# Starting the expert stage slot by slot in a two-layer decoder trunk with PEER channel mixers

### What does this kernel compute?

```python
def peer_ffn(xn, w_query, sub_keys, peer_u, peer_v):
    ...
    sk = jnp.einsum('thcd,ckd->thck', q, sub_keys).astype(jnp.float32)
    top_s, top_i = lax.top_k(sk, PEER_TOPK)
    cand_s = top_s[:, :, 0, :, None] + top_s[:, :, 1, None, :]
    cand_i = top_i[:, :, 0, :, None] * PEER_KEYS + top_i[:, :, 1, None, :]
    ...
    best_s, best_pos = lax.top_k(cand_s, PEER_TOPK)
    idx = jnp.take_along_axis(cand_i, best_pos, axis=-1)
    gate = jax.nn.softmax(best_s, axis=-1)
    ...
        h = jnp.einsum('thkd,td->thk', peer_u[ib], xb).astype(jnp.float32)
        a = (gb * jax.nn.gelu(h, approximate=False)).astype(xb.dtype)
        return jnp.einsum('thk,thkd->td', a, peer_v[ib])
...
def hybrid_layer(x, ...):
    z = rms_norm(x, norm1_g) @ w_in
    y_a, y_b, y_c, y_d = ...   # four mixers on column groups of z
    x = x + y @ w_out          # y: the four, each with a norm per head
    x = x + peer_ffn(rms_norm(x, norm2_g), w_query, sub_keys, peer_u, peer_v)
```

### What does the change do?

The first 48 slots (before: 40, in ten chunks of four) are handled one at a time, with a point for the second tile's work ahead of every slot on all four of the engines that compute. The second tile's projections, attention pieces and the routing of heads 1 to 3 are cut into smaller pieces and put at these points, in a new order (the values' projection and query blocks come earlier). Routing the first head makes its first eight indices from an 8 x 8 block of candidates and completes the lists of 16 afterwards. Buffer 3 is free after `z 1 6` in place of the values' projection, buffers 3 and 4 change places, and buffer 6 and the late ones join at other slots. The two rooms of held query weights are swapped, and the first of these loads is issued after `z 1 12`. The calculation and the bytes moved are the same. The diff, cut to its core (VectorE's and ScalarE's further pieces follow the same pattern):

```diff
-    jobs += z(1, 4, 5, 6, 7) + [act("zs", 1), act("v", 1)] + zb(1) + z(1, 8) + s(4) + s(5)
-    jobs += [ring("qa", 2), ring("qa", 3)] + z(1, 9) + [act("sk", 0, 1)] + z(1, 10)
-    jobs += [act("t", 4)] + s(6) + z(1, 11, 12)
-    jobs += [act("t", 5)] + s(7) + [act("o", 4)] + z(1, 13, 14)
-    jobs += [act("t", 6), act("o", 5), act("qa", 4), act("qa", 5)]
-    jobs += [act("t", 7), act("o", 6), act("sk", 0, 2), act("pool", 1, 0), act("pool", 1, 1)]
-    jobs += [act("o", 7)]
-    jobs += [act("ys", 1), act("qa", 6), act("qa", 7)]
-    jobs += yb(1) + [act("sk", 0, 3)]
-    jobs += [dve("oy", 1, 0), dve("oy", 1, 1)] + xT("x2T", 1)
-    jobs += [act("q", 8), act("q", 9)]
-    jobs += [act("sk", 0, 4)] + [act("qb", i) for i in range(8)]
+    jobs += z(1, 4, 5) + [act("v", 1)] + z(1, 6, 7, 8)
+    jobs += [act("zs", 1)] + z(1, 9, 10) + zb(1) + [ring("qa", 2), ring("qa", 3), act("sk", 0, 1)] + s(4) + s(5)
+    jobs += z(1, 11, 12, 13, 14) + [act("qa", 4), act("qa", 5), act("t", 4)] + s(6) + [act("t", 5)] + s(7)
+    jobs += [act("o", 4), act("sk", 0, 2), act("o", 5), act("t", 6), act("o", 6), act("t", 7), act("o", 7)]
+    jobs += [act("qa", 6), act("qa", 7), act("sk", 0, 3), act("pool", 1, 0), act("pool", 1, 1), act("ys", 1)]
+    jobs += yb(1) + [dve("oy", 1, 0), dve("oy", 1, 1)] + xT("x2T", 1)
+    jobs += [act("q", 8), act("q", 9), act("sk", 0, 4)] + [act("qb", i) for i in range(8)]
...
-AHEAD_OF_KEYS = 13
-TAIL = [13] * AHEAD_OF_KEYS + [8, 8, 2] * (HEADS - HELD_Q // 2) + [3] * 4
+BEATS = 48
+TAIL = [8, 8] + [8, 8, 2] * (HEADS - HELD_Q // 2) + [3] * 4
...
-LATE_SLOTS = {9 * CH: (8,), 10 * CH: (9, 10), 12 * CH: (Q_SLOT,)}
+LATE_SLOTS = {9: (6,), 43: (8,), 47: (9, 10), 57: (Q_SLOT,)}
...
-    order, table = list(range(WO)), []
+    order, table = [0, 1, 2, 4, 3, 5], []
...
-SINGLE = {c for c in range(10)} | {NBLK * CHUNKS - 1}
+SINGLE = {c for c in range(BEATS // CH)} | {NBLK * CHUNKS - 1}
...
-        held_room = [scores_room, x_room, blocks(gather[:, Q_SLOT, :])]
+        held_room = [x_room, scores_room, blocks(gather[:, Q_SLOT, :])]
...
+            behind = 0 if m else BEATS // CH
             if m == 0:
-                apart |= set(range(AHEAD_OF_KEYS + 1))
-            for c in range(CHUNKS):
+                apart |= {0, 1}
+                for _ in range(BEATS):
+                    next(first)
+                    next(peer)
+            for c in range(behind, CHUNKS):
                 if not slices_first:
                     next(peer)
                 begun, before_chunk = ran, spent
-                while (ran < len(slices) and spent * (CHUNKS - 2) < (c + 1) * total
+                while (ran < len(slices) and spent * (CHUNKS - 2 - behind) < (c - behind + 1) * total
...
             ready(sp, 0, ("z", 1, 12))
+            sp.dma_start(held_room[0], wall_d[0, (NZ + NV + 8 + 4) // 2]).then_inc(s_wheld[0], 16)
+            ready(sp, 0, ("z", 1, 14))
             sp.dma_start(held_room[1], wall_d[0, (NZ + NV + 8 + 6) // 2]).then_inc(s_wheld[1], 16)
-            ready(sp, 0, ("z", 1, 14))
...
-                            ready(pool, 0, [("z", 1, 1), ("z", 1, 3), ("z", 1, 5), ("v", 1), ("v", 1),
+                            ready(pool, 0, [("z", 1, 1), ("z", 1, 3), ("z", 1, 5), ("z", 1, 6), ("v", 1),
                                             ("z", 1, 8), ("z", 1, 10)][SLOT[n]])
...
-            z(1, 4, 5, 6, 7)
+            z(1, 4, 5)
+            values(1)
+            z(1, 6, 7, 8)
+            yield
+
+            yield
             z_sums(1)
-            values(1)
+            yield
+            z(1, 9)
+            yield
+            z(1, 10)
+            yield
             z_spreads(1)
-            z(1, 8)
+            query("qa", 2)
+            yield
+            query("qa", 3)
+            yield
+            key_scores(0, 1)
             done(pe, 0, ("zb", 1, 3))
             scores_of(4)
             scores_of(5)
-            query("qa", 2)
-            query("qa", 3)
-            z(1, 9)
-            key_scores(0, 1)
-            z(1, 10)
-            yield
-
+            yield
+            for i in (11, 12, 13, 14):
+                z(1, i)
+                yield
+            yield
+            query("qa", 4)
+            yield
+            query("qa", 5)
+            yield
             turned(4)
             scores_of(6)
-            z(1, 11, 12)
             yield
             turned(5)
             scores_of(7)
+            yield
             out_of(4)
...
+        def own_diagonal(act, n):
+
+            c, j = divmod(n, CH)
+            k = c % 4 * CH + j
+            if n % TOPK == 0:
+                act.wait_ge(s_gate, n // TOPK + 1)
+            act.wait_ge(s_hone, CH * singles(c) + j + 1)
+            nc.scalar.activation(gel[:, c % 2, j:j + 1], hdot[:, c % 3, j:j + 1], ACT.Gelu).then_inc(s_gl, 1)
+            act.wait_ge(s_gl, gelus(c) + j + 1)
+            nc.scalar.activation(amp[:, c % 2, j:j + 1], gel[:, c % 2, j:j + 1], ACT.Copy,
+                                 scale=gate[:, c // 4 % 2, k:k + 1]).then_inc(s_a, 1)
+            act.wait_ge(s_a, n + 1)
+            if n >= NDIAG:
+                act.wait_ge(s_yc, n - NDIAG + 1)
+            nc.scalar.activation(diag[:, n % NDIAG, :], ident64, ACT.Copy, scale=amp[:, c % 2, j:j + 1]).then_inc(s_dg, 1)
...
                 if cg in SINGLE:
-                    apart_diagonals(act, cg)
+                    for n in range(cg * CH, (cg + 1) * CH):
+                        own_diagonal(act, n)
+                        if n < BEATS:
+                            yield
+                    if cg * CH < BEATS:
+                        continue
                 else:
...
+            def route_in_steps(head):
+
+
+                key_side(dve, 0, head, 0)
+                yield
+                key_side(dve, 0, head, 1)
+                candidates(dve)
+                yield
+                best_experts(dve, head)
+                yield
+                expert_numbers(dve, head)
+                yield
 
...
             second_factor(0)
-            route_keys(dve, 0, 0)
-            route_first_experts(dve)
+            route_first(dve)
+            yield
+
+            yield
+            route_gate(dve, 0, 0)
+            yield
+            yield
             reciprocal_root(("zs", 1), 2, tile[1])
+            yield
+            yield
             normalise_z(1)
+            yield
+            yield
+            yield from route_in_steps(1)
             biases(4)
             biases(5)
-            route_gate(dve, 0, 0)
+            yield
+            pool_tile(1, 0)
+            yield
+            route_gate(dve, 0, 1)
             attention_weights(4)
             yield
-
             attention_weights(5)
+            yield
             biases(6)
-            pool_tile(1, 0)
+            yield
+            biases(7)
             yield
             attention_weights(6)
-            biases(7)
+            yield
             pool_tile(1, 1)
             yield
             attention_weights(7)
+            yield
+            yield from route_in_steps(2)
             conv_taps(1, 0)
             conv_gate(1, 0)
             yield
             conv_taps(1, 1)
             conv_gate(1, 1)
             yield
...
+        def route_first(dve):
+
+
+            vals, spare = (c[:, :, :].rearrange("p a b -> p (a b)") for c in (cand, cand2))
+            block = spare[:, 0:64]
+            for c in range(2):
+                done(dve, 0, ("ska", c))
+                chain(dve, V.max(top_v[:, c, 0:8], scores[:, 0, c, :]))
+                chain(dve, V.max_index(top_i[:, c, 0:8], top_v[:, c, 0:8], scores[:, 0, c, :]))
+            chain(dve, V.tensor_tensor(block.rearrange("p (a b) -> p a b", a=8),
+                                       top_v[:, 0, 0:8].unsqueeze(2).to_broadcast([P, 8, 8]),
+                                       top_v[:, 1, 0:8].unsqueeze(1).to_broadcast([P, 8, 8]), ALU.add))
+            chain(dve, V.max(best_v[:, 0:8], block))
+            chain(dve, V.max_index(best_p[:, 0:8], best_v[:, 0:8], block))
+            first_indices(dve, 0, 8, 3)
+            for c in range(2):
+                chain(dve, V.match_replace(sc2[:, c, :], top_v[:, c, 0:8], scores[:, 0, c, :], -BIG))
+                chain(dve, V.max(top_v[:, c, 8:16], sc2[:, c, :]))
+                chain(dve, V.max_index(top_i[:, c, 8:16], top_v[:, c, 8:16], sc2[:, c, :]))
+            chain(dve, V.tensor_tensor(cand[:, :, :], top_v[:, 0, :].unsqueeze(2).to_broadcast([P, TOPK, TOPK]),
+                                       top_v[:, 1, :].unsqueeze(1).to_broadcast([P, TOPK, TOPK]), ALU.add))
+            chain(dve, V.match_replace(spare, best_v[:, 0:8], vals, -BIG))
+            chain(dve, V.max(best_v[:, 8:16], spare))
+            chain(dve, V.max_index(best_p[:, 8:16], best_v[:, 8:16], spare))
+            first_indices(dve, 8, TOPK, 4)
+
+        def first_indices(dve, at, keys, bits):
+
+
+            ks, shape = slice(at, at + 8), [P, 2, 8, keys]
```

(202 more changed lines are left out.)

83 lines of the change are left out of this document (31 added, 52 removed).

### Where does the old version spend its time?

How to read it: one execution, slowest core, us unless ns; L and a number is a source line. 1 busy time by engine, 2 the same in 40 slices (tenths; PEclk the granted TensorE clock), 3 DMA queues, 4 the chain that set the end, 5 groups by cost and what they waited for, 6 DMA issues and landing times.

```text
span 2875.2 us, 37298 instructions
## 1 busy us (share of the span) xinstructions
PE 2053.7 (71%) x13064; PEld 1032.7 (36%) x13064; DVE 2020.5 (70%) x4504; ACT 1638.6 (57%) x4467; POOL 1224.1 (43%) x1028
## 2 busy tenths in 40 slices
PE   8988698777968776677776877668777555555555
PEld 7645364345624342243332533224343111111111
DVE  4776668887576788866667678876656766677665
ACT  4445567865455678645546567764545545555454
POOL 0243443543344444544444344454444444444443
PEclk9989899889979898898888989888888777777777
DMA  6699999999999999999999999999999999999998
GB/s 261 234 390 409 421 421 421 419 413 421 421 420 421 421 421 419 415 421 421 421 420 410 421 421 418 404 412 421 421 421 421 421 421 419 419 420 419 420 419 337
DMA packets 161883, 1171.15 MB, mean 407 GB/s; under 512 B 17952, under 2 KB 18208, under 8 KB 19872
## 3 DMA queue, kind: packets, MB, share of 16 engines
q0 software_dynamic: 147456, 1073.81, 90.3%
q1 hardware_dynamic: 14240, 94.97, 8.0%
HBM read 1166.61 MB, written 2.10 MB: 406 GB/s over the span
## 4 chain that ended last, share of the span: by engine, by line
DMA 52%; PE 21%; DVE 17%; ACT 8%; issue 2%; POOL 0%; ACTq 0%; DVEq 0%; SPq 0%
DMA gather<-experts,idx 52%; PE ysum L1121 10%; DVE gather L2120 7%; PE bank L673 6%; ACT amp L1531 3%; DVE gather L2118 3%; ACT L1521 3%; ACT diag L1536 1%; PE bank L931 1%; ACT gel L1521 1%; PE bank L830 1%; DVE sd L1624 0%; DVE shared L1670 0%; DVE scratch L2047 0%; DVE scratch L2051 0%
## 5 line engine op out<-in xcount | busy, mean ns | idle before, releaser
L605 POOL DMA_INDIRECT gather<-experts,idx x1024 | 1223.9, 1195 | 1629.1 <-PE ysum L1121 1333.4
L1121 PE MATMUL ysum<-gather,diag 64*64 64x512 f32 x8192 | 1222.5, 747 | 727.9 <-ACT diag L1536 720.0
L2120 DVE CUSTOM_DVE_ANT_0 gather<-gather,xc 128x1024 f32<-128x1024 f32 x534 | 649.0, 1224 | 469.9 <-DMA gather<-experts,idx 467.9
L1121 PEld LDWEIGHTS ysum<-gather,diag 64*64 64x64 f32 x8192 | 356.0, 167 | 1498.8 <-ACT diag L1536 926.5
L2118 DVE TENSOR_TENSOR gather<-gather,xc 128x1024 f32<-128x1024 f32 x490 | 586.4, 1222 | 215.2 <-DMA gather<-experts,idx 213.5
L1517 ACT ACTIVATE gather<-gather 128x1024 f32<-128x1024 f32 x490 | 515.6, 1053 | 321.2 <-DVE gather L2118 319.9
L673 PE MATMUL bank<-xnT,w 128*128 128x256 f32 (+1 forms) x1680 | 374.3, 378 | 0.0
L673 PEld LDWEIGHTS bank<-xnT,w 128*128 128x128 f32 x1680 | 306.9, 191 | 74.0 <-issue 35.2
L1521 ACT ACTIVATE gel<-hdot 128x4 f32<-128x4 f32 x245 | 50.3, 205 | 473.5 <-DVE hdot L2120 472.0
L1536 ACT ACTIVATE diag<-cc,amp 128x64 f32<-128x64 f32 x980 | 257.1, 333 | 0.0
L1521 ACT ACT_TABLE_LOAD x108 | 138.6, 1283 | 190.2 <-DVE hdot L2120 189.9
(11 more groups left out here) (199 smaller groups left out, 1745.4 us busy)
## 6 DMA issues: line engine op xcount, KB each, us to landing
w<-weights SPq DMA_DIRECT2D x68, 1024.0 KB, 9.2
gather<-experts,idx POOLq DMA_INDIRECT x1024, 16.7
gather<-weights SPq DMA_DIRECT2D x12, 1024.0 KB, 18.1
x<-weights SPq DMA_DIRECT2D x2, 1024.0 KB, 14.0
scores<-weights SPq DMA_DIRECT2D x2, 1024.0 KB, 17.2
y_out<-x SPq DMA_DIRECT2D x4, 512.0 KB
x<-x_in SPq DMA_DIRECT2D x2, 512.0 KB, 6.0
g2b<-g_rows SPq DMA_DIRECT2D x2, 512.0 KB, 18.2
```

What stands on the lines that cost most here:

```text
L605: pool.indirect_dma_start(gather[:, SLOT[n], :], None, uv_d[m // 2], bass.IndirectOffsetOnAxis(ap=idx[:, g % 2, k:k + 1], axis=0)).then_in ...
L1121: mm = nc.tensor.matmul(ysum[outs, q * 512:(q + 1) * 512], diag[toks, n % NDIAG, :], gather[toks, SLOT[n], DM + hf * 512:DM + (hf + 1) * 512],
L2120: e = V.tensor_tensor_reduce(out=gather[:, SLOT[n], 0:DM], in0=gather[:, SLOT[n], 0:DM], in1=xc[:, :], scale=1.0, scalar=0.0, op0=ALU.mult ...
```

### What were the times without the change?

| | before |
|---|---|
| time, median of 3 runs | 2876.72 us (2875.16 to 2880.81) |
| profiled execution, its own time / span | 2877.28 us / 2875.2 us |
| DMA moved, mean rate | 1171.15 MB, 407 GB/s |
| of that, expert gathers (1024) | 1073.81 MB |
| busy share TensorE / VectorE / ScalarE / GpSimd | 71% / 70% / 57% / 43% |
| chain that ended last, by kind | DMA 52%, TensorE 21%, VectorE 17%, ScalarE 8%, issue 2% |

### What happened to the run time?

The edit hardly moved the run time (+0.19%).

| | before | after |
|---|---|---|
| time, median of 16 runs each | 2876.12 us (2873.15 to 2880.81) | 2882.07 us (2879.59 to 2884.32) |
| ratio to before | | 1.0019, 95% interval 1.0012 to 1.0026 |
| span of the profiled execution | 2875.2 us | 2880.1 us |

What follows compares the result with a forecast made beforehand. The prediction took DMA to bound the kernel almost everywhere. Closing about half of some 15 us of early holes (7 us) and starting the stream 3 us earlier summed to 10 us less: 2867 us, range 2856 to 2878.

Steps and rivals of the forecast that it cites:

- the kernel is bound by DMA: Almost everywhere; from 250 us on DMA is fully busy at 421 GB/s, so gains lie between the first gather and 250 us.
- about half of 15 us of holes: Between the first gather and 250 us: single slots, earlier free buffers and an earlier load win 7 us.
- stand 9.1 us for the held query weights: TensorE before its next projection: said to wait 9.1 us, to be eased by issuing the load two projections earlier.
- the first gather goes out 3 us sooner: Routing before the first index: less VectorE work, some 1.9 us and about 1 us, starts the stream 3 us earlier.
- no engine is full between 150 and 300 us: The argument against new holes from 48 rigid beats: no engine is full in those windows.
- strongest risk: 150 to 300 us: each engine's longest piece holds up every slot, new holes of 10 us or more, 2886 us; slower 0.12.
- the dismissal: 150 to 300 us: new holes of 10 us or more were argued against because no engine is full there.

### Why was the forecast wrong: the holes it closed were there, the ones it opened were dismissed?

The forecast was 2867 us, 10 us less; measured were 2882.07 against 2876.12 us, 0.19% more. A slot is one gathered expert row for each of 128 tokens, a piece is a part of the second tile's mixer work that an engine does between slots, and a hole is the time by which the DMA engines fell short of 421 GB/s. Point by point:

- **That the kernel is bound by DMA and the change can win or lose only before 250 us: right.** The holes of the first 288 us are 66.6 us before and 70.8 us after, 4.2 of the 4.9 us by which the spans (2875.2 and 2880.1 us) differ.
- **That the change closes about half of 15 us of holes: right in kind, and too small for the early ones.** Between 90 and 145 us the holes went from 13.8 to 2.9 us. Handling the slots singly is most of it: with four pieces and four slots in turn, the changed kernel had 9.7 us of early holes. One reading in this term was wrong: the forecast let TensorE stand 9.1 us for the held query weights. That was the length of the transfer; TensorE did other work during most of it and stood 2.9 us. The change did remove that wait.
- **That the first gather goes out 3 us sooner: right (3.8 us, 89.5 in place of 93.3 us). That this is worth 3 us: wrong.** With the shorter routing of the first head alone the first gather was issued 3.5 us sooner, and the kernel took 2875.57 us, a ratio of 0.9999 (0.9990 to 1.0008). GpSimd waited 6.7 in place of 3.7 us for the buffer that still held the values' weights. The term was added as if a stream that starts sooner ends sooner; what set the stream's pace there was when buffers came free.
- **That no engine is full between 150 and 300 us and so 48 rigid beats (one piece, then one slot, in a fixed order) open no holes: wrong, and this is the step that turned the sign.** The forecast had named holes of 10 us or more between 150 and 300 us as its strongest risk, and dismissed them by busy shares. Between 145 and 240 us the holes went from 7.2 to 22.5 us with VectorE busy 77% from 150 to 200 us (38.3 of 50 us). The average says little in two ways. VectorE stood 6.9 us in one piece at 144 to 151 us with later slots behind it, and in the 20 us from 168 to 188 us, where it waited for nobody, it was 95% busy. The reading did not hold in itself either: in the kernel before TensorE was busy 24.27 of 25 us from 225 to 250 us. But the new holes opened at 145 to 225 us, where TensorE had been busy 18 to 22 us of each 25 before, so a correct reading of the busy shares would not have shown them.

**The main cause.** In the changed kernel each of the first 48 slots passes VectorE, ScalarE and TensorE, and on each it can stand behind a piece of the second tile's work, which may itself wait for a piece on another engine. VectorE no longer waited for gathers (3.9 us from 90 to 250 us, before 24.3) but for TensorE and ScalarE (33.1 us, before 9.4), 6.9 us of it in one piece with a later slot's dot product behind it. The buffers therefore came free too late, and the DMA engines ran out of gathers: 214 and 332 GB/s from 150 to 175 and 175 to 200 us, 409 and 411 before. Two runs show it, each of them from one side:

- With VectorE alone running two slots ahead of its pieces from the 15th beat, and all else as changed, the kernel took 2874.81 us: 7.3 us less, level with the kernel before. That wins the lost time back, though 16.0 us of late holes stay where there had been 7.2: the early holes that the change closed make up for them.
- With gelu replaced by a copy in the first 48 slots, so that ScalarE loads no table for a slot, it took 2873.88 us, 8.2 us less; with the same done to the first 40 slots of the kernel before, nothing changed (2875.32 us, a ratio of 1.0000), though its loads from 90 to 290 us fell from 14 to 7 (here from 20 to 9). The change had put nine loads of 1.28 us ahead of a single slot's gelu where there had been four, and had put them where VectorE, TensorE and GpSimd wait for them in turn.

Both together gave 2871.51 us, 10.6 us less and not 15.5, so they are to a part one wait: what ScalarE holds up, VectorE later stands for. Without gelu VectorE's longest stand for the scores fell from 6.9 to 3.9 us. (Taken relative to the kernel before on the same chip, which was 0.5 to 0.8 us shorter in these runs, the gains are 6.5, 7.7 and 9.8 us.) The handling of slots singly is not the cause by itself: with four pieces and four slots in turn the changed kernel took 2880.30 us, with 6.5 us less of late holes and 6.8 us more of early ones. What is left of the late holes with both edits, 12.0 us, is not explained by a run. The trace points at VectorE's own pace: from 168 to 188 us of the changed kernel a piece of about 2 us between any two dot products lets it take a slot every 3.2 us, where 421 GB/s would bring one every 2.5 us, and 6.2 us of its late holes lie there (290 GB/s). No run changed the size of these pieces, so this part is argued and not shown. Another suspect, the four buffers that join at later slots (43, 47 and 57 in place of 36, 40 and 48), explains little: until 200 us both kernels have the same seven buffers, and from 200 to 240 us the holes are 2.6 us before and 2.7 us after.

The trace before had a row that bears on the dismissal: VectorE's waits for gathers between 90 and 250 us, 24.3 us. As we read it, this is the slack by which its pieces could wait for other engines without cost, and the change spent it. The Trainium skill, in "PSUM — Partial Sum Buffer", section "Engine vs sequencer instructions", says that the queues of ScalarE, VectorE and GpSimd are strictly first in, first out. The trace agrees: VectorE was idle for 6.94 us before 150.82 us, and the dot product behind the waiting piece then ran at 152.59 us without a wait for a DMA. In "ScalarE: Activation LUTs", section "What ACT_TABLE_LOAD costs", it gives about 1283 ns for the load and 1380 ns more for a drain. The trace agrees with the first, 1283 ns in every group; of the second it shows nothing: the load at 140.88 us began 0.01 us after the activation before it ended (140.59 + 0.28), and gelu ran at 142.18 us, 0.02 us after the load. What counts here is the measured 1.28 us.

### What carries over to other kernels?

Where two streams of work share engines that run in order, read the waits and not the busy share alone. In this kernel VectorE had slack while it waited for the transfers, and none once it waited for other engines with landed data behind it, at 77% busy over 50 us. Then compare the time from item to item, piece included, with the time from transfer to transfer: 3.2 us against 2.5 us here. When pieces are put between the items of a stream, let an engine's item go a step or two ahead of the piece that waits for another engine (tried here on VectorE alone), and keep functions of different tables from alternating in front of single items. An earlier start of a stream is worth its time only if what paces the stream next, here the free buffers, comes earlier too.

### What did the runs show of the hardware?

- A table load on ScalarE took 1283 ns in every group from 90 to 290 us, and the nine ahead of a slot's gelu had 0.2 us of idle time before them in all. Whether the loads cost anything depended on the schedule: leaving out those for the slots' gelu was worth 8.2 us in the changed kernel (20 loads down to 9) and nothing in the kernel before (14 down to 7).
- The rate of the DMA engines was steady while gathers were waiting for them, 419 to 422 GB/s in 29 (before) and 28 (after) of the 35 slices from 288 us to the last but one, and fell to 214 GB/s over 25 us when GpSimd was waiting for buffers.
